# The first layer of a hybrid trunk: which of two units of positions goes through the mixers first

## The edit

In layer 0 alone the second unit goes first. The input of block 2 is loaded first (2 MB), and that of blocks 0 and 1 (4 MB) after the second unit's four input weight tiles. All of the second unit's gating runs between the passes of its recurrence; its results are kept in the memory of the first unit's area, which isn't yet in use, so some first steps of the first unit's recurrence wait for it. Then the second unit's output projection and its w1 (eight tiles) run between the passes of the first unit's recurrence and in its gating, and at the end the first unit's projection and w1, for which all eight tiles are loaded again. w2 and layers 1 to 3 keep their order.

```diff
@@ -316,7 +316,9 @@
             if p < 3:
                 conv(p + 1)
             yield "c", p
-            if p:
+            if p and (l, u) == (0, 1):
+                o.step("ya", p - 1)
+            elif p:
                 for b in bs:
                     o.step("ga", l, p - 1, b, tiles[1], o.bank("ya", l, p - 1, b))
                 if p == 4:
@@ -341,10 +343,6 @@
         o.release(tile, "v", l, TILES[u][-1])
 
     def sgu_mix(l, u, tile):
-        o.step("vsd", l, u)
-        for t in TILES[u]:
-            o.step("vn", l, t)
-        yield
         for g in range(4):
             for b in BLOCKS[u]:
                 o.step("ug", l, g, b, tile, o.bank("ug.gelu", l, g, b))
@@ -353,40 +351,193 @@
                 o.step("mx", l, g, b, o.bank("mx.t", l, g, b))
         o.release(tile, "ug", l, 3, LAST[u])
 
-    def even_layer(l, tiles, filler):
-
+    def vnorm(l, u):
+        o.step("vsd", l, u)
+        for t in TILES[u]:
+            o.step("vn", l, t)
+    def w1_order(l, bs, order):
+        for fq, b in order:
+            if fq == order[0][0]:
+                w1_four(l, fq, b)
+            for fl in range(4):
+                if fq != order[0][0]:
+                    w1_group(l, fq, b, fl)
+                if fl == 3 and b == bs[-1]:
+                    o.release(w1t[fq], "w1", l, fq * 4 + 3, b)
+                yield (fq, b) if fl == 3 else None
+    def first_layer(tiles):
+        o.step("sgu_in", 0)
+        tv = o.load("w_in_ab", 0, 3)
+        tu = o.load("w_in_ab", 0, 2)
+        o.step("wst", 0)
+        o.step("x_rest", tv)
+        ada = []
+        for at, p in lru(0, 1, tiles):
+            if (at, p) == ("i", 0):
+                for c4 in range(4):
+                    o.step("ga", 0, c4, 2, tiles[1], o.bank("ga.gelu", 0, c4, 2))
+                o.release(tiles[1], "ga", 0, 3, 2)
+                ada.append(ada_load(0))
+            if (at, p) == ("n", 1):
+                o.step("sgrow1", 0, o.bank("sgrow.rs", 0))
+            if (at, p) == ("i", 1):
+                for _ in sgu_v(0, 1, tv):
+                    pass
+                ada.append(ada_load(0))
+            if (at, p) == ("u", 1):
+                o.step("sgrow2", 0, o.bank("sgrow.rt", 0))
+            if (at, p) == ("n", 2):
+                wout[0] = [o.load("w_out_ab", 0, 0)]
+            if (at, p) == ("i", 2):
+                for g in range(4):
+                    o.step("ug", 0, g, 2, tu, o.bank("ug.gelu", 0, g, 2))
+                o.release(tu, "ug", 0, 3, 2)
+                second = [o.load("w_in_ab", 0, 0), None]
+            if (at, p) == ("q", 2):
+                o.step("vsd", 0, 1)
+            if (at, p) == ("u", 2):
+                for t in TILES[1]:
+                    o.step("vn", 0, t)
+                ada_use(*ada.pop(0))
+                wout[0].append(o.load("w_out_ab", 0, 1))
+            if (at, p) == ("n", 3):
+                ada_use(*ada.pop(0))
+                o.step("gw", 0, 0)
+                ada.append(ada_load(0))
+            g = {("n", 3): 0, ("u", 3): 1, ("n", 4): 2, ("i", 4): 3}.get((at, p))
+            if g is not None:
+                o.step("mx", 0, g, 2, o.bank("mx.t", 0, g, 2))
+            if (at, p) == ("n", 4):
+                for kc in range(KC):
+                    o.step("h0", kc, 0)
+        other = lru(0, 0, second)
+        next(other)
+        wo0, wo1 = wout[0]
+        for dc in oproj(0, 2):
+            if dc in (0, 4, 6):
+                next(other)
+            if dc in (2, 6):
+                ada_use(*ada.pop(0))
+                ada.append(ada_load(0))
+            if dc == 3:
+                o.release(wo0, "op", 0, 2, 3)
+                ada.append(ada_load(0))
+        o.release(wo1, "op", 0, 2, 7)
+        w = w1_order(0, (2,), [(fq, 2) for fq in range(8)])
+        done = set()
+        def more(n):
+            for _ in range(n):
+                end = next(w, None)
+                if end and end[0] < 6:
+                    w1t[end[0] + 2] = o.load("ffn_w1", 0, end[0] + 2)
+                elif end:
+                    done.add(end[0])
+        gv = None
+        for at, p in other:
+            if (at, p) == ("c", 0):
+                ada_use(*ada.pop(0))
+                w1t[0] = o.load("ffn_w1", 0, 0)
+                drive(background, 3)
+            elif (at, p) == ("i", 0):
+                ada_use(*ada.pop(0))
+                second[1] = o.load("w_in_ab", 0, 1)
+                w1t[1] = o.load("ffn_w1", 0, 1)
+                o.step("g2b2", 0, 0, 3, 0)
+                drive(background, 3)
+            elif background:
+                drive(background, 6)
+            else:
+                more(1)
+                trickle(1)
+            if at in ("n", "u") and p in (2, 3):
+                if ada:
+                    ada_use(*ada.pop(0))
+                if (at, p) == ("u", 3):
+                    tv = o.load("w_in_ab", 0, 3)
+                    gv = sgu_v(0, 0, tv)
+                else:
+                    ada.append(ada_load(0 if ada_next[0] < 12 else 1))
+            if p == 4 and at in ("n", "c"):
+                next(gv)
+                next(gv)
+        tu = o.load("w_in_ab", 0, 2)
+        for _ in gv:
+            pass
+        wo0 = o.load("w_out_ab", 0, 0)
+        wo1 = None
+        trickle(len(xq))
+        vnorm(0, 0)
+        for _ in sgu_mix(0, 0, tu):
+            more(1)
+            if not wo1 and 6 in done:
+                wo1 = o.load("w_out_ab", 0, 1)
+        for _ in w:
+            pass
+        if not wo1:
+            wo1 = o.load("w_out_ab", 0, 1)
+        wout[0] = [wo0, wo1]
+        w1t[0] = o.load("ffn_w1", 0, 0)
+        w1t[1] = o.load("ffn_w1", 0, 1)
+        for _ in oproj(0, 0):
+            pass
+        for dc in oproj(0, 1):
+            if dc == 3:
+                o.release(wo0, "op", 0, 1, 3)
+                late = ada_load(1)
+        o.release(wo1, "op", 0, 1, 7)
+        w1t[2] = o.load("ffn_w1", 0, 2)
+        two_steps()
+        order = [(0, 0), (1, 0), (0, 1), (1, 1)] + [(fq, b) for fq in range(2, 8) for b in BLOCKS[0]]
+        for end in w1_order(0, BLOCKS[0], order):
+            drive(background, 2)
+            if end and end[1] == 1:
+                fq = end[0]
+                if fq < 5:
+                    w1t[fq + 3] = o.load("ffn_w1", 0, fq + 3)
+                if late:
+                    ada_use(*late)
+                    late = None
+                if 0 < fq < 4:
+                    late = ada_load(1)
+            if not background:
+                trickle(1)
+        trickle(len(xq))
+        ffn_second(0, ada_gen(1))
+
...
-    agen0 = ada_gen(0)
     for _ in range(4):
-        next(agen0)
+        ada_use(*ada_load(0))
     first = start_tiles()
     for kc in range(KC):
-        o.step("h0", kc, 0)
-    even_layer(0, first, lambda: next(agen0, 0))
+        o.step("h0", kc, 1)
+    first_layer(first)
...
+    FIRST = Gating(bigb, bigf, 2, v=0, vg=1024, u=(10768, 11280, 11792, 12304), tmp=(7184, 7696), smv=15888)
+    FIRST_GA = [bigf(12816 + c4 * 512, 512) for c4 in range(4)]
...
                 if c4:
                     q.wait_ge("hsum", l, unit(b), c4 - 1)
+                elif l == 0 and b < 2:
+                    q.wait_ge("yb", 0, 3, 2)
...
+                elif (l, u) == (0, 0):
+                    q.wait_ge("ya", 0, 3, 2)
...
                 q.wait_ge("ga", l, c4, b)
-                act(banks[bk[0]][:], banks[bk[0]][:], AF.Gelu_apprx_tanh).then_inc(*q.mark("gelu", "ga.gelu", l, c4, b))
+                out = FIRST_GA[c4] if (l, b) == (0, 2) else banks[bk[0]][:]
+                act(out, banks[bk[0]][:], AF.Gelu_apprx_tanh).then_inc(*q.mark("gelu", "ga.gelu", l, c4, b))
...
     def sync_program(e):
         q = Queue(e, sems, done, count, final)
         q.run(e.dma_start(out=PT[:], in_=params[:, :])).then_inc(*q.mark("in_params", "in_params", by=16))
+        for kc in range(KC):
+            q.run(e.dma_start(out=XS[:, kc, 1024:1536], in_=xin[:, kc, 1024:1536])).then_inc(*q.mark("in_x%d1" % kc, "x_in", kc, 1, by=16))
         q.run(e.dma_start(out=CF[:], in_=cfd[:, :])).then_inc(*q.mark("in_cf", "in_cf", by=16))
-        q.run(e.dma_start(out=CS[:], in_=cs256[:, :, :])).then_inc(*q.mark("in_cs", "in_cs", by=16))
-        for kc in range(KC):
-            q.run(e.dma_start(out=XS[:, kc, 0:1024], in_=xin[:, kc, 0:1024])).then_inc(*q.mark("in_x%d0" % kc, "x_in", kc, 0, by=16))
         for s in steps:
...
+                q.run(e.dma_start(out=rows[l].bst[0:1, :, :], in_=sgu_bs[j:j + 1, :, :])).then_inc(*q.mark("in_chunk_b", "sgu_bs", l, by=16))
+            elif k == "x_rest":
                 t, = a
                 q.wait_ge("ld", t.uid)
                 for kc in range(KC):
-                    q.run(e.dma_start(out=XS[:, kc, 1024:1536], in_=xin[:, kc, 1024:1536])).then_inc(*q.mark("in_x%d1" % kc, "x_in", kc, 1, by=16))
```

(57 more changed lines are left out.)

89 lines of the change are left out of this document (44 added, 45 removed).

## The program it belongs to

```python
def run_trunk(x, cond, lru_h0, ...):
    for l in range(DEPTH):                      # DEPTH = 4, layers 0 and 2 are even
        sh1, sc1, g1, sh2, sc2, g2 = ada_mod(cond, w_ada[l], b_ada[l])
        h = x * (1 + sc1) + sh1
        if l % 2 == 0:
            xa, ga, ub, vb = jnp.split(h @ w_in_ab[j], 4, axis=-1)
            # mixer A: conv, two scans (one per direction), summed, times gelu(ga)
            ya, h_f, h_b = lru_mixer(xa, ga, ...)
            # mixer B: gelu(ub) * (ws @ layer_norm(gelu(vb)) + bs), in chunks of 128 positions
            yb = sgu_mixer(ub, vb, ...)
            mix = jnp.concatenate([ya, yb], axis=-1) @ w_out_ab[j]
        else:
            mix = fourier_mixer(h) @ w_out_c[j]
        x = layer_norm(ALPHA * x + g1 * mix, ln_g[l, 0], ln_b[l, 0])
        h = x * (1 + sc2) + sh2
        f = jnp.square(jax.nn.relu(h @ ffn_w1[l])) @ ffn_w2[l]     # 1024 -> 4096 -> 1024
        x = layer_norm(ALPHA * x + g2 * f, ln_g[l, 1], ln_b[l, 1])
```

## Where the time went without the edit

| what | value |
|---|---|
| time, median of 3 runs | 2206.32 us (2157.59, 2206.32, 2448.13) |
| the profiled execution's own time | 2142.67 us, span 2141.1 us |
| TensorE busy with matmuls (PE) | 1948.0 us, 91% of the span |
| DVE, ACT, POOL busy | 1112.4, 837.5, 202.3 us |
| first recurrence step on DVE (L1354) | 49.53 us |
| last scan of the first unit's recurrence | 159.65 us, 2.35 us long |
| TensorE's piece of the chain of waits in the first unit's gating | 40.35 us, from 179.22 us |
| granted TensorE clock, mean of the slowest core | 0.964 |

### Its profile

The page is one execution under the profiler, slowest core; times in us unless marked ns, Lnnn a source line. Parts: engine busy times, 40 slices in busy tenths (PEclk is TensorE's granted clock), DMA queues, the critical chain, the costliest instruction groups (busy, mean ns, idle before and its releaser), DMA issues.

```text
span 2141.1 us, 26752 instructions; the slowest of 8 cores (2121.6 to 2141.1 us)
## 1 busy us (share of the span) xinstructions
PE 1948.0 (91%) x11280; PEld 949.2 (44%) x11280; DVE 1112.4 (52%) x1729; ACT 837.5 (39%) x1306; POOL 202.3 (9%) x258
## 2 busy tenths in 40 slices
PE   2468799999999999999988879999999998999997
PEld 1134344444445544444433434444445554444446
DVE  0587775551247466322478867556124846642235
ACT  1583573430014543320169457443002554332013
POOL 1001100100000310000011120010000031000000
PEclk9689899999999999999999989999999999999999
DMA  8973267494473035765252525748446302333212
GB/s 176 177 128 60 40 100 133 85 153 81 91 185 84 1 60 99 135 118 102 46 105 44 105 39 99 133 85 151 86 89 187 84 1 40 63 56 56 43 40 100
DMA packets 32031, 195.88 MB, mean 91 GB/s; under 512 B 3596, under 2 KB 6180, under 8 KB 11304
## 3 DMA queue, kind: packets, MB, share of 16 engines
q0 software_dynamic: 23184, 163.85, 43.2%
q1 hardware_dynamic: 8728, 30.33, 4.2%
HBM read 351.64 MB, written 6.34 MB: 167 GB/s over the span
## 4 chain that ended last, share of the span: by engine, by line
PE 70%; DVE 12%; DMA 8%; ACT 7%; issue 3%; POOL 0%; SPq 0%; ACTq 0%; DVEq 0%
PE pb L940 69%; DVE XS L1288 4%; DMA RING<-w_ada 4%; ACT BIG L1131 3%; DVE BIG L1296 2%; DVE BIG L1420 2%; DMA XS<-xin 2%; DVE BIG L1288 1%; DMA RING<-w_in_ab 1%; ACT L1131 1%; ACT BIG L1134 1%; DVE XS L1296 1%; PE pb L1095 1%; ACT HB L1131 1%; DMA RING<-w_out_ab 1%
## 5 line engine op out<-in xcount | busy, mean ns | idle before, releaser
L940 PE MATMUL pb<-BIG,RING 128*128 128x512 bf16 (+1 forms) x3968 | 865.7, 376 | 4.8 <-DVE BIG L1288 2.6
L940 PE MATMUL pb<-HB,RING 128*128 128x512 bf16 x3648 | 832.2, 388 | 22.7 <-DVE BIG L1296 5.1
L940 PEld LDWEIGHTS pb<-BIG,RING 128*128 128x128 bf16 x3968 | 383.2, 99 | 427.3 <-issue 17.5
L940 PEld LDWEIGHTS pb<-HB,RING 128*128 128x128 bf16 x3648 | 359.2, 100 | 467.9 <-issue 45.6
L1296 DVE SCALAR_TENSOR_TENSOR BIG<-pb,BIG 128x512 bf16<-128x512 f32 x384 | 259.9, 689 | 321.3 <-ACT BIG L1131 320.7
L1296 DVE SCALAR_TENSOR_TENSOR XS<-pb,MOD,XS 128x512 f32<-128x512 f32 (+1 forms) x196 | 143.8, 739 | 499.9 <-PE pb L940 499.9
L1131 ACT ACTIVATE BIG<-pb 128x512 bf16<-128x512 f32 (+1 forms) x432 | 249.6, 596 | 391.3 <-PE pb L940 374.6
L1131 ACT ACTIVATE HB<-XS 128x512 bf16<-128x512 f32 (+1 forms) x196 | 121.5, 621 | 632.3 <-DVE XS L1296 619.3
L1288 DVE TENSOR_TENSOR XS<-XS,pb 128x1024 f32<-128x1024 f32 (+1 forms) x200 | 231.1, 1174 | 9.4 <-PE pb L1095 6.4
L940 PE MATMUL pb<-BIG 128*128 128x512 bf16 (+4 forms) x472 | 112.8, 373 | 57.5 <-ACT BIG L1134 36.5
L1131 ACT ACTIVATE HB<-XS,B2T,G2T 128x512 bf16<-128x512 f32 x168 | 127.3, 806 | 87.4 <-DVE XS L1288 87.4
(11 more groups left out here) (80 smaller groups left out, 868.3 us busy)
## 6 DMA issues: line engine op xcount, KB each, us to landing
RING<-ffn_w POOLq DMA_DIRECT2D x82, 1024.0 KB, 8.5
RING<-w_ada POOLq DMA_DIRECT2D x48, 1024.0 KB, 12.2
RING<-w_in_ab POOLq DMA_DIRECT2D x15, 1024.0 KB, 13.4
RING<-w_out_ab POOLq DMA_DIRECT2D x8, 1024.0 KB, 11.6
BIG<-pd SPq DMA_DIRECT2D x4, 2048.0 KB, 17.1
BIG<-w_out_c SPq DMA_DIRECT2D x4, 2048.0 KB, 8.0
XS<-xin SPq DMA_DIRECT2D x8, 512.0 KB, 39.2
yout<-XS SPq DMA_DIRECT2D x8, 512.0 KB, 2.8
```

Of the source, the lines that this page charges most:

```text
L940: return q.run(e.matmul(out, lhsT=lhsT, rhs=rhs, start=start, stop=stop, **kw))
```

## Forecast, written ahead of the run

Behind about 360 us TensorE bounds the kernel; idle matmul time ahead could be won. Stages ending near 37, 122, 256, 300 and 451 us put w2 some 24 us earlier: 2,130 us from 2,143 to 2,158, range 2,095 to 2,172.

## Timing with the edit

The kernel now needs 1.6% more time.

The kernel became slower by 1.6%: the ratio to the kernel before is 1.0162, with a 95% interval of 1.0083 to 1.0241. The medians, 2304.18 us against 2181.95 us of four runs each, contain runs in which the cores of one die had a lower clock; the undisturbed runs are 2176.27 and 2183.91 us against 2136.46 and 2157.59 us. The slowest core's span in the profile went from 2141.1 to 2174.7 us, 33.6 us longer.

A forecast was written before the change was run, and what follows sets the result against it.

The forecast's parts named there:

- The recurrence starts 12 us earlier, since 2 MB less are loaded.: Kernel start: 4 MB of w_ada and 2 MB of input need about 37 us, so the recurrence starts some 12 us earlier.
- The small mixer ends near 122 us.: Second unit's recurrence in layer 0, with no w1 beside it: 85 us with its gating, ending near 122.
- The large recurrence lasts 112 us, plus 22 us for the work beside it.: First unit's recurrence in layer 0: 112 us as before, plus 22 for projection, about half of w1 and norm; ends near 256.
- The gating and the rest of w1 take 44 us to the projections.: First unit's gating, 40 us of TensorE before, with the rest of the second unit's w1 beside it: projections start near 300.
- Projection, w1, norm and conditioning take 151 us.: Last stretch before w2 in layer 0: 28 us projection, 111 us w1, 12 us norm and w_ada; w2 starts near 451.
- The way to the other side that the prediction named: Large recurrence: all w1 groups, projection sums and norm add 45 us, not 22; w2 no earlier, 2,165 us; no separate chance.

## Looking back

### Why the prediction was wrong

It was forecast that the time would fall from a level of 2,143 to 2,158 us to 2,130 us, with w2 starting 24 us earlier. The kernel became slower, ratio 1.0162 (1.0083 to 1.0241), with w2 starting 33 us later, at 508.1 instead of 474.85 us. The direction and the range were wrong. Of the sum behind the forecast, two terms failed: 22 us for the work put beside the large recurrence, which cost about twice that, and the first unit's gating, beside which the rest of w1 was taken to cost next to nothing.

**The main cause** is the swap itself. Before, the second unit's recurrence ran between the pieces of the first unit's projection and w1 and cost TensorE little: in the 272 us that held them all TensorE idled 23 us, for all reasons together. After, the small mixer stands alone in front, 73 us (52.5 to 125.3); in the stage around it TensorE is busy 53 of 77 us, at a granted clock of 0.78. With the swap alone, and nothing of the second unit beside the large recurrence, w2 started at 499.5 us, 25 us later than before, or 17 without the 7.6 us that this kernel waits for w1 tiles. Up to w2 TensorE then idles 128.9 us instead of 115.9, and is busy 370.6 instead of 359.1, at a granted clock of 0.90 instead of 0.92: about half of the loss is idle time, and the rest goes with the lower clock. One part of the swap's cost may be a matter of order alone: TensorE waits 12.1 us, with the swap alone as in the change, for the first unit's modulated input, which ScalarE makes only behind the small recurrence. No run made it earlier, so what of the 25 us that would win back stays open. **The second cause** is w1 between the passes: with it taken out and the rest of the change kept, w2 started at 494.0 instead of 508.1 us and the median was 2161.96 us, ratio 1.0107 (1.0085 to 1.0128). The intervals of the two ratios overlap, so the two causes are split by w2's start and not by the time. So of the 33 us, 19 belong to the swap with the projection and the norm beside the large recurrence, and 14 to w1 between the passes.

Step by step, as the prediction had it:

- *The recurrence starts 12 us earlier, since 2 MB less are loaded.* It did not. The input landed at 52 us, as 4.25 MB of weights now move beside it and share the transfers; before, those waited for the input. With that wait put back it landed at 41 us, but then the weights were late, the large recurrence started 2.5 us later (127.8 against 125.3 us), and nothing was won. In the first 125 us of the change the DMA engines were busy 97% of the time, and this one change of order within them won nothing.
- *The small mixer ends near 122 us.* It ended about there: the large recurrence's first step on VectorE is at 125.3 us. That was luck: it started at 52.5 us and not at 37, and took 73 us and not 85.
- *The large recurrence lasts 112 us, plus 22 us for the work beside it.* It lasted 154.3 us (125.3 to 279.6), 42 more than before and not 22. With nothing of the second unit beside it, it lasted 97.9 us; with projection and norm, 126.3; with w1 as well, 154.3. Each of the two added 28 us, where 22 were given to both. The projection and the norm add theirs in the first pass (31.7 us became 57.9), w1 adds 8.4 us there and 19.6 in the last three passes. The only prices given for the 22 were instruction times on VectorE and ScalarE, and such a sum leaves out the waits of a chain that hops between in-order queues. The premise that both engines were nearly full was also read from the middle 40 us; over the whole recurrence before (54 to 162 us) VectorE was busy 68% and ScalarE 71%.
- *The gating and the rest of w1 take 44 us to the projections.* They took 63.6 us: the first matmul of the first unit's projection starts at 343.2 us. Before, the gating took 37.8 us, from the end of the last scan at 162.0 to the projection's first matmul at 199.8, with TensorE busy 31.9 us of it. (The 40.35 us from 179.22 in the chain of waits, on which the forecast rests, are half projection; the figure is near the right one by luck.) The 13 groups of w1 that were left cost 1.73 us each (a tile's 6.9 us by four), 22.5 us, and 37.8 and 22.5 make 60.3. The step failed in taking w1 to lie beside the gating, where little was idle: in the change TensorE was busy 57.8 of the 63.6 us.
- *Projection, w1, norm and conditioning take 151 us.* They took 165 us (343.2 to 508.1); the waits for the norm (4.8 and 3.8 us) and for conditioning tiles (2.0 us) are 10.6 us of it. TensorE was busy 153 us.

The sum was 451 us and it came to 508: 20 us too little for the large recurrence, 20 for the gating, 14 for the rest and 3 for the start. The way to the other side that the prediction named, 45 us and not 22 on the large recurrence, is what happened there (42 us over the 112 before), but it was given as a reason for no gain, with 2,165 us, and the gating's 20 us came on top.

**Why w1 stretches the recurrence.** Besides the 8.4 us in the first pass it adds 19.6 us to the last three (83.2 against 63.6 us), with 15 groups in them, 1.3 us each, against 1.73 us that a group costs on TensorE standing alone. Single resources don't explain it. One matmul instead of eight per group left passes two and three as they were (54.1 against 54.4 us), though at a lower clock (0.68 against 0.84), so TensorE's share is not cleanly priced. VectorE's steps at an eighth of their width took 2.8 us off all three passes. Without the Square on ScalarE passes two and three fell from 54.4 to 48.0 us, of a possible 44.4. Without it and with the conditioning tiles short, the three passes took 72.4 us and w2 started at 489.6 us. So each resource has a part at most; what the rows show beside them is the handover between engines. The waits of VectorE in the change from 191 to 275 us, and in the kernel without w1 between the passes from 184 to 248 us (engine and line, waited for, us in total, times, longest):

```profile
DVE BIG L1489 <- ACT BIG L1316: 16.5, 8, 4.8
DVE BIG L1481 <- ACT pb L1316: 2.1, 2, 1.2
```

```profile
DVE BIG L1480 <- ACT BIG L1315: 5.8, 3, 2.2
DVE BIG L1480 <- ACT pb L1315: 3.0, 1, 3.0
```

That is 18.6 against 8.8 us, 10 us more with w1; all of the 16.5 us are waits of w1's last step. VectorE's last step of w1 waits for ScalarE's Square, which stands in ScalarE's queue among the recurrence's own steps, and the next scan stands behind that step in VectorE's queue. In the timeline of the change, a w1 group with its hop, late in the third pass, and the wait of 10.2 us that TensorE then has for a conditioning tile, in the fourth:

```profile
240.46 0.69 DVE L1489 SCALAR_TENSOR_TENSOR BIG<-pb,BIG 128x512 bf16<-128x512 f32 x1 [3.30 <-ACT BIG L1316]
```

```profile
253.28 1.01 PE L1125 MATMUL pb<-SCB,RING 128*128 128x2 bf16 x32 [10.17 <-DMA RING<-w_ada]
```

That tile was issued at 237.7 us, when a slot came free, and the order of steps reached it at 243.1 us, 10 us before it had landed; w1's tiles now hold slots of the same ring. The Trainium skill, "PSUM — Partial Sum Buffer", section "Engine vs sequencer instructions", says that ScalarE's and VectorE's queues are strictly first in, first out, and that matmuls start and finish in program order. The trace agrees: VectorE sits 3.30 us before a w1 step while the rest of its list waits behind it. That this handover makes up what is left is argued from these waits, not shown by a run of its own: about 9 of the 19.6 us stay open.

### What to carry to other kernels

Before moving a latency-bound piece out from under a throughput-bound one, debit what hiding it was worth: here TensorE idled 23 us at most on its account where it was, and moving it in front cost 17 to 25 us. Work put between the steps of a chain that hops between in-order engines is not free because each engine has idle time; price it by what it does to the chain's period (passes of 19 to 23 us became 27 to 29), not by its instruction times alone. And where the bounding engine has little idle time in a stage, what is put "beside" it is added nearly in full: here 22.5 us of w1 beside a gating of 37.8 us made 63.6.

### What the runs showed of the hardware that was not expected

Transfers in flight together delay each other, whichever is needed first: block 2's input of 2 MB landed at 52 us with 4.25 MB of weights moving beside it and at 41 us when they waited for it, at much the same rate in all (166 and 169 GB/s in the first 40 us).

Behind a short wait TensorE was found slower. Behind a wait of 3.88 us for a conditioning tile, eight 512-column matmuls of the second unit's projection took 3.58 us; eight of the same shape took 1.89 us some 12 us earlier. Timeline of the change, TensorE alone:

```profile
139.35 1.89 PE L1125 MATMUL pb<-BIG,RING 128*128 128x512 bf16 x8
...
150.50 1.01 PE L1125 MATMUL pb<-SCB,RING 128*128 128x2 bf16 x32 [3.88 <-DMA RING<-w_ada]
151.38 3.58 PE L1125 MATMUL pb<-BIG,RING 128*128 128x512 bf16 x8
```

The stretches around the two (stretch and length, busy us of PE, PEld, DVE, ACT and POOL with their counts, granted clock, DMA share, GB/s):

```profile
139.00:141.30 2.30, 2.30 (x16) 1.10 (x15) 0.43 (x2) 2.17 (x3) 2.28 (x3) 1.00 0.00 0
150.50:155.00 4.50, 4.50 (x45) 2.29 (x46) 0.17 (x2) 0.00 (x0) 0.57 (x1) 0.50 1.01 142
```

That is TensorE at its higher and at its lower level, 2.4 and 1.2 GHz; it was busy without a gap from 134.0 to 146.6 us and idle for the 3.88 us ahead of the second stretch. The Trainium skill, "TensorE: Matmul & The Clock Gate", section "Wait — 56ns, not 53.3ns?", gives 426.7 ns from one matmul of 512 columns to the next at the lower level and 215.7 ns at the higher. The rows agree with it roughly: 3.58 and 1.89 us for eight, with the end of the last one in each.

Taking matmuls away may also lower the clock for those that stay. With seven eighths of w1's matmuls gone from beside the recurrence the granted clock there was 0.68 instead of 0.84. How much of that the missing matmuls did is not shown: ahead of the edit, from 54 to 125 us, that run had 0.74 where the change had 0.78, and with all of w1 gone from between the passes the clock there (184 to 253 us) was 0.79.
